# Two weight chunks of an MLP down product split in one operation of 2048 columns

## The edit

In the halves that have block steps, an ordinary step's two chunks (58 pairs, always in neighbouring slots) are no longer converted and subtracted one by one. At the first chunk both engines do nothing; at the second ScalarE waits for both loads and until TensorE is through with the second slot, and converts 2048 columns in one operation, and VectorE subtracts 2048 columns in one. Each operation adds 2 to its semaphore, so the first chunk of the pair is announced together with the second. Up products, block steps and the halves without block steps keep one operation a chunk.

```diff
--- before.py
+++ after.py
@@ -116,6 +116,13 @@
             for _e in range(2):
                 BLOCK_CHUNKS[(B_MLP2 if _l else B_MLP1) + 64 * _g + 32 + 16 * _q + 2 * BLOCK_ORDER[_q].index(_j) + _e] = (BLOCK_COUNT, _e)
             BLOCK_COUNT += 1
+WIDE_CHUNKS = {}
+for _l, _g, _q in BLOCK_PHASES:
+    for _t in range(8):
+        for _e in range(2):
+            _c = (B_MLP2 if _l else B_MLP1) + 64 * _g + 32 + 16 * _q + 2 * _t + _e
+            if _c not in BLOCK_CHUNKS:
+                WIDE_CHUNKS[_c] = _e
 BLOCK_CHUNKS_AFTER = [sum(len(BLOCK_STEPS[q]) for _, _, q in BLOCK_PHASES[:r + 1]) for r in range(len(BLOCK_PHASES))]
 
 
@@ -605,12 +612,20 @@
                 if c.least() >= CHUNKS:
                     return
                 slot = c.mod(NSLOT)
+                part = None if c.terms else WIDE_CHUNKS.get(c.base)
+                if part == 0:
+                    return
+                if part == 1:
+                    act.wait_ge(landed[slot - 1], c.div(NSLOT).times(16).value(16))
                 act.wait_ge(landed[slot], c.div(NSLOT).times(16).value(16))
                 if c.least() >= NSLOT:
                     act.wait_ge(s.mm_done, c.value(1 - NSLOT))
                 k, second = (None, 0) if c.terms else BLOCK_CHUNKS.get(c.base, (None, 0))
                 if second:
                     act.wait_ge(s.sums_made, k + 1)
+                if part == 1:
+                    A(whi[:, slot - 1:slot + 1, :], raw[:, slot - 1:slot + 1, :], ACT.Copy).then_inc(s.hi_done, 2)
+                    return
                 A(whi[:, slot, :], raw[:, slot, :], ACT.Copy).then_inc(s.hi_done, 1)
                 if second:
                     if k >= 2:
@@ -1100,7 +1115,14 @@
                 k, second = (None, 0) if c.terms else BLOCK_CHUNKS.get(c.base, (None, 0))
                 if k is not None and not second:
                     weight_sums(c.base, slot, k)
+                part = None if c.terms else WIDE_CHUNKS.get(c.base)
+                if part == 0:
+                    return
                 dve.wait_ge(s.hi_done, c.value(1))
+                if part == 1:
+                    both = slice(slot - 1, slot + 1)
+                    TT(wlo[:, both, :], raw[:, both, :], whi[:, both, :].bitcast(F32), SUB).then_inc(s.lo_done, 2)
+                    return
                 TT(wlo[:, slot, :], raw[:, slot, :], whi[:, slot, :].bitcast(F32), SUB).then_inc(s.lo_done, 1)
                 if second:
                     if k >= 2:
```

## What the kernel has to compute

```python
D_MODEL, SEQ = 2048, 256
D_FF = 4 * D_MODEL

def first_block(...):
    ...
    h = rms_norm(x, norm_mlp_g[l])
    x = x + jnp.square(jax.nn.relu(h @ w_mlp_up[l])) @ w_mlp_down[l]
    return rms_norm(x, final_g)

def hybrid_layer(...):
    ...
    u = rmsnorm(x, g_mlp) @ w_up
    return x + jnp.square(jax.nn.relu(u)) @ w_down
```

## Where the time went without the edit

| | before |
|---|---|
| median of 3 runs | 2666.14 us (2665.62 to 2667.29) |
| the profiled execution's own time | 2667.68 us |
| its span | 2666.0 us |
| TensorE matmul busy | 2656.8 us (100%), 13478 instructions |
| VectorE busy | 1988.2 us (75%), 2876 instructions |
| ScalarE busy | 1369.1 us (51%), 1865 instructions |
| granted TensorE clock | 0.999 |
| chain that ended last | PE 94%, DVE 4%, DMA 1%, ACT 1%, issue 1% |

### Profiler output for the unedited kernel

One profiled execution on the slowest core, in us unless ns is written; L12 is line 12 of the kernel. 1 busy time (PEld: TensorE's weight loads), 2 busy tenths in 40 slices (PEclk: granted clock), 3 DMA queues, 4 the chain that ended last, 5 costly groups with the idle time before them and its releaser, 6 DMA issues.

```text
span 2666.0 us, 39598 instructions
## 1 busy us (share of the span) xinstructions
PE 2656.8 (100%) x13478; PEld 2243.8 (84%) x13478; DVE 1988.2 (75%) x2876; ACT 1369.1 (51%) x1865; POOL 30.3 (1%) x64
## 2 busy tenths in 40 slices
PE   9999999999999999999999999999999999999999
PEld 7888888888888888888888888888788888888887
DVE  5687876555555778798797577878787977879886
ACT  6455555444444554555554454456555555455453
POOL 0100000000000000000000000000000000000000
PEclk9999999999999999999999999999999999999999
DMA  7655556666665566566566555545555665656565
GB/s 275 227 173 188 185 169 195 207 198 194 204 192 186 177 197 202 185 195 199 187 207 203 189 178 172 175 151 189 171 173 189 199 197 189 205 188 195 186 202 175
DMA packets 141721, 511.06 MB, mean 192 GB/s; under 512 B 16134, under 2 KB 16439, under 8 KB 141464
## 3 DMA queue, kind: packets, MB, share of 16 engines
q1 hardware_dynamic: 136312, 493.86, 57.4%
q0 software_dynamic: 3840, 12.86, 1.5%
q10 hardware_dynamic: 1440, 2.62, 0.3%
HBM read 505.08 MB, written 4.21 MB: 191 GB/s over the span
## 4 chain that ended last, share of the span: by engine, by line
PE 94%; DVE 4%; DMA 1%; ACT 1%; issue 1%; SPq 0%; ACTq 0%; DVEq 0%
PE acc L1952 26%; PE acc L1953 13%; PE acc L1967 5%; PE acc L1984 4%; PE acc L1986 4%; PE acc L1985 4%; PE pS L1984 3%; PE pT L1986 3%; PE pS L1986 3%; PE pT L1984 3%; PE pS L1985 3%; PE pT L1985 3%; PE acc L1968 2%; PE pO L1984 1%; PE pO L1985 1%; PE pO L1986 1%
## 5 line engine op out<-in xcount | busy, mean ns | idle before, releaser
L1104 DVE TENSOR_TENSOR wlo<-raw,whi 128x1024 fp32r<-128x1024 f32 x938 | 1144.3, 1223 | 456.3 <-ACT whi L614 450.5
L614 ACT ACTIVATE whi<-raw 128x1024 fp32r<-128x1024 f32 x938 | 990.5, 1057 | 802.4 <-PE pT L1986 246.7
L1952 PE MATMUL acc<-a_w,whi 128*128 128x512 f32 x2944 | 1046.2, 400 | 0.1
L1953 PE MATMUL acc<-a_w,wlo 128*128 128x256 f32 x2944 | 827.3, 281 | 0.0
L1952 PEld LDWEIGHTS acc<-a_w,whi 128*128 128x128 f32 x2944 | 553.6, 188 | 137.8 <-issue 0.8
L1953 PEld LDWEIGHTS acc<-a_w,wlo 128*128 128x128 f32 x2944 | 556.6, 189 | 0.7
L1967 PE MATMUL acc<-a_w,whi 128*128 128x512 f32 x592 | 214.8, 405 | 0.0
L1968 PE MATMUL acc<-a_w,wlo 128*128 128x256 f32 x592 | 165.9, 280 | 0.0
L825 ACT ACTIVATE t<-acc 128x256 f32<-128x256 f32 x128 | 49.1, 383 | 176.8 <-PE acc L1953 175.1
L1967 PEld LDWEIGHTS acc<-a_w,whi 128*128 128x128 f32 x592 | 111.4, 188 | 27.0 <-issue 2.0
L1500 DVE TENSOR_TENSOR t<-acc,t 128x256 f32<-128x256 f32 x128 | 54.1, 423 | 79.2 <-ACT t L825 79.0
(11 more groups left out here) (496 smaller groups left out, 3962.5 us busy)
## 6 DMA issues: line engine op xcount, KB each, us to landing
raw<-stream SPq DMA_DIRECT2D x938, 512.0 KB, 3.4
gbias<-gateb POOLq DMA_DIRECT2D x12, 256.0 KB, 3.8
X<-x_rows POOLq DMA_DIRECT2D x4, 512.0 KB, 6.8
bias_scratch<-brow POOLq DMA_DIRECT2D x8, 256.0 KB, 5.7
q<-bias_scratch POOLq DMA_DIRECT2D x8, 256.0 KB, 4.0
out<-X ACTq DMA_DIRECT2D x8, 256.0 KB, 5.2
xF<-x SPq DMA_DIRECT2D x6, 256.0 KB, 6.9
bias<-bias_scratch POOLq DMA_DIRECT2D x8, 128.0 KB, 3.6
```

The lines of the kernel that those rows point to most:

```text
L614: A(whi[:, slot, :], raw[:, slot, :], ACT.Copy).then_inc(s.hi_done, 1)
L1104: TT(wlo[:, slot, :], raw[:, slot, :], whi[:, slot, :].bitcast(F32), SUB).then_inc(s.lo_done, 1)
L1952: MM(ps, wh, wide[:, k0 + k, :], start=start and k == 0, stop=False, skip_group_check=True)
L1953: last = MM(ps[:, 0:T], wl, wide[:, k0 + k, 0:T], start=False, stop=not start and k == KC - 1, skip_group_check=True)
```

## Forecast, written ahead of the run

The prediction took TensorE as the limit where the change acts. About 1.8 us more waiting in each of 6 groups, 11 us in sum, took 2666 us to 2677 us, with a range of 2672 to 2682 us.

## Timing with the edit

Run time went up by 0.61%.

| | before | after |
|---|---|---|
| median | 2666.16 us (2665.62 to 2667.29) | 2682.77 us (2680.91 to 2683.34) |
| ratio to before | | 1.0061 (95% interval 1.0045 to 1.0077) |
| span of the profiled execution | 2666.0 us | 2681.7 us |
| TensorE matmul busy | 2656.8 us | 2661.5 us (99%) |
| VectorE busy | 1988.2 us | 1982.6 us (74%) |

A forecast was written before the change was run, and what follows sets the result against it.

The forecast's parts named there:

- the price of a group: At the change to a down product's second half, TensorE waits about 1.8 us more in each of 6 groups.
- The corners' late start: At the change to the second half, VectorE's unbroken work starts near 1010.9 and not 1009.03, 1.85 us later.
- The rest of VectorE's work there: VectorE's unbroken work at the change of halves saves 0.05 us itself, because the second pair moves within it.
- The steps in which TensorE takes ordinary and block steps in turn: Alternating steps: VectorE ends near 1011.0, TensorE asks at 1011.07; almost no margin, but hardly a loss.
- The wait of 0.2 us for the last part copy: At the change to the second half, before the change to the kernel, TensorE already waits 0.2 us for VectorE's last part copy.
- The claim that the group without a second half has slack: Where no second half follows in a down product, the rest has slack; no loss was counted there.
- the opening pair: Pair at the change to the second half: 1.88 + 2.29 = 4.17 us from 1006.79, delaying VectorE's work behind it.
- the saving: Over 58 pairs, roughly 9 us of VectorE and 14 us of ScalarE time, which TensorE doesn't see.

## Looking back

### Why the prediction missed: the mechanism was right, its size and its extent were not

The prediction said: slower, because VectorE's unbroken work at the change from the first to the second half of a down product starts late, 1.8 us in each of six groups, 11 us in sum, 2677 us, at most 2682 us. Measured were 16.6 us and 2682.77 us, ratio 1.0061 (1.0045 to 1.0077). The step that failed is the price of a group, 1.8 us: it was 2.4 us in four groups, 2.9 us in the first and 4.6 us in the second, and 0.4 us in the seventh, which was put at nothing. These are growths of one profiled execution, and they add up to 17.6 us.

**The main cause.** A wide pair is converted only when the second of its two slots is free. The kernel before had the first chunk behind it by then: it was converted at 1004.07 us and subtracted from 1005.90 to 1007.12 us, in time in which VectorE had nothing else to do, and the second chunk's subtraction began at 1007.88 us. From the start of ScalarE's conversion to the first corner it was 2.24 us before and is 4.23 us now. From there VectorE works for 14 us with hardly a pause, on corners, weight sums and part copies, and TensorE waits for the last of them, so the lateness comes out whole: 2.04 us in a group where it was read. TensorE pays it in two waits, some 0.7 us at the first ordinary step of the second half, for the corner that frees its bank, and some 1.3 us at the first block step. With only the six pairs that open the second halves wide, the kernel took 2679.65 us beside 2665.69 us for the kernel before, 14.0 us more. Some 2 us of this are late loads in two groups; the rest is 2.0 to 2.4 us a group. With the conversion in singles and only the subtraction wide the kernel took 2672.96 us beside 2665.69 us, 7.3 us more and 1.1 us in most groups, since the wide subtraction lasts 1.06 us longer than a single one. With the subtraction in singles behind a wide conversion it took 2679.18 us beside 2665.69 us, 13.5 us more and 2.0 us in each group: the wide conversion by itself makes the whole lateness, as both subtractions have to follow it.

**The term that was mis-sized.** Four of the six groups grew by 2.4 us, not by 1.8:

- The corners' late start was worked out as 1.85 us and is 1.99 us. The wide conversion takes 1.92 us (1.88 was inferred from the operations of 1024 and 1536 columns), and the subtraction starts 0.10 us after its end, where the sum had nothing between them.
- The rest of VectorE's work there was to get 0.05 us shorter and got 0.05 us longer.
- The steps in which TensorE takes ordinary and block steps in turn were called hardly a loss. They cost 0.05 to 0.1 us each: TensorE's weight loads stand 0.40 us apart there and not 0.23, and 0.12 us of this is made up at the next load. The three in a first half cost 0.22 to 0.24 us together, and one like them in the second half up to 0.1 us. With these the group comes to 2.4 us, 14.5 us over six groups. The range was to cover this, upwards by a tenth or two for each such step, but it ended at 2682 us.
- The wait of 0.2 us for the last part copy, which the prediction read in the kernel before, is 0.3 us: the weight loads stand 0.66 us apart (1022.40 to 1023.06 us), and 0.13 us is made up at the next one. The sum didn't use it.

**What the sum left out.** The first group lost 0.5 us more: the loads of a pair's two slots, issued 0.6 us apart, took 4.9 and 5.5 us to land (the median is 3.4 us), and ScalarE stood waiting for them for 1.2 us. The second lost 2.2 us more. VectorE waited 0.7 us before its weight sums, for a load that was issued at 1186.2 us and took 4.7 us:

```profile
1191.00 0.69 DVE L1143 TENSOR_TENSOR sums<-raw 128x512 f32<-128x512 f32 x1 [0.71 <-issue]
```

After TensorE's longer wait there its granted clock fell to half for a few matmuls (0.50 from 1202 to 1204 us), which cost the other 1.6 us. A wide subtraction frees both slots at once, so their loads are issued together. That this makes them land late fits with the run that subtracted chunk by chunk, where no group grew by more than 2.0 us, but it isn't shown: other pairs of loads landed in time. The claim that the group without a second half has slack was wrong by 0.4 us.

**What the prediction didn't see at all.** It took the opening pair as the only one that matters. Two more steps of each group carry half as much or more, hidden behind it. With only the last ordinary step of each first half wide the kernel took 2673.10 us beside 2664.21 us, 8.9 us more, though TensorE gets that pair within 0.1 us of its time: VectorE comes to the next weight sums and their low parts 2 us late, and the corners start 1.1 us late. With only the ordinary step behind the first block step of the second half wide it took 2672.71 us beside 2665.85 us, 6.9 us more: the low parts that VectorE makes for the third block step come 1.5 us later, where those of its first chunk had 0.9 us of slack and those of its weight sums 0.3 us. The costs of the three alone, 14.0, 8.9 and 6.9 us, add up to 29.8 us and the whole change costs 16.6 us. The first two make the same corners late, and the longer lateness covers the shorter one. TensorE's wait at the change of halves covers the third: in the kernel with all pairs wide, the third block step of a second half waits for nothing. So making only the largest single again brought the time to 2676.27 us, where 2668 us were expected, and making both at the change of halves single brought it to 2676.25 us (beside 2664.21 us), no better. With only 18 other pairs wide, the second and the last two ordinary steps of the second halves, the kernel took 2668.22 us beside 2665.85 us, ratio 1.0007 (0.9998 to 1.0017). That is within the noise of the times, but each of the six groups grew by 0.4 us in the profiled execution, so these pairs aren't quite free.

**What the change saved, and why it is less than it looks.** The prediction took two single operations as 2.45 us on VectorE and 2.12 us on ScalarE, twice the duration of one, and the saving as 9 and 14 us in all. Two single subtractions back to back take 2.36 us from first start to last end, against 2.29 us for the wide one: 0.07 us, because the end of one overlaps the start of the next. The busy time of VectorE fell by 5.6 us and that of ScalarE by 10.4 us, none of it where TensorE waited. The Trainium skill, "Perfetto Trace Analysis", section "Optimizing Scalar/DVE Operations", gives some 60 ns of access overhead for each VectorE operation on SBUF, and says that a profile shows about twice that, as one half overlaps with the next instruction; the 0.07 us saved for one operation less agree. The same section says that where these engines "are causing bubbles on other engines, breaking up instructions may allow work to be completed sooner". The traces agree, and this case is that sentence read backwards: the two small operations were the better form, since the first filled a gap that the large one leaves empty.

### What to carry to other kernels

Before two operations are merged, ask when the inputs of the second are ready. The merged one starts then, and whatever gap the first had filled is lost; if the engine has a dense stretch behind it that another engine waits for, the lateness comes out whole, however idle the engine is on average. Several chains that are late by similar amounts hide each other, so the cost of each alone doesn't add up, and undoing only the worst gives back less than it costs alone.

### What the runs showed of the hardware that was not expected

In the second group TensorE had stopped for some 2.7 us between two weight loads (1197.46 to 1200.13), and a little later its granted clock was at the lower of its two levels, 1.2 GHz, for the end of one block step. The view by windows of the kernel after (window, its us, busy us of PE, PEld, DVE, ACT and POOL, then the granted clock, DMA share and GB/s):

```profile
1200.00:1202.00 2.00, 1.87 (x7) 1.52 (x8) 2.00 (x2) 0.79 (x1) 0.00 (x0) 0.92 0.09 31
1202.00:1204.00 2.00, 2.00 (x6) 1.60 (x5) 1.97 (x4) 0.27 (x1) 0.00 (x0) 0.50 0.27 49
1204.00:1206.00 2.00, 2.00 (x8) 1.55 (x8) 1.97 (x3) 0.95 (x1) 0.00 (x0) 0.73 1.01 410
1206.00:1210.00 4.00, 4.00 (x19) 3.32 (x18) 3.57 (x4) 2.52 (x3) 0.00 (x0) 1.00 0.75 232
```

Its matmuls stood 0.43 us apart there and not 0.23. The other groups' stops, of 2.0 us and less, left the clock at 1.00. So did one of 2.7 us (2292.84 to 2295.54) with only the opening pairs wide: the granted clock from 2290 to 2298 us was 1.00 there. So the length of the stop alone doesn't tell whether the clock falls. The Trainium skill, "TensorE: Matmul & The Clock Gate", section "Wait — 56ns, not 53.3ns?", gives 426.7 ns from start to start for 512 columns at the lower level; the trace's 0.43 us agrees. At the full level it gives 215.7 ns, and the trace has 0.227 us here, with a new weight load for each matmul; for this kernel the trace's figure is the one to use.
